# Constant products on TensorE in the waits of a router's chain, and another order of its transposes

## The edit

A helper `keep_busy(n)` is added, which issues n products of a constant (`ident`, stationary) with a constant (`ones`, read as 512 columns), float32, into PSUM bank 7; nobody reads the result. It is called with 3 between the transposes of tiles 2 and 3, with 5 after the last logits, with 2 after the position sums, with 2 after the first table and with 3 after the second. In `route` the transposes of tile 3 now stand ahead of the logits of tile 2. Before the first constant products TensorE waits until VectorE has read bank 7 (`op_v` at 8).

```diff
--- before.py
+++ after.py
@@ -1527,17 +1527,32 @@
                     if st in (TURN_AFTER, TURN_AFTER + 1):
                         x_transpose(2 * layer + 1, st - TURN_AFTER)
 
+            def keep_busy(n):
+
+                for _ in range(n):
+                    t_.matmul(ps[:, 7, :].rearrange("p (a n) -> p a n", a=4), ident[:, :], ones[:, :].unsqueeze(1).to_broadcast([P, 4, P]),
+                              start=True, stop=True)
+
             def route(layer):
                 pe.wait_ge(op_v, layer * 2 * TT + 5)
-                for t in range(TT):
-                    if t >= 2:
-                        x_transpose(2 * layer + 1, t)
+
+                def logits(t):
                     pe.wait_ge(xT_a, layer * TT + t + 1)
                     pe.wait_ge(xT_v, layer * TT + t + 1)
                     for k in range(KD):
                         ins = t_.matmul(ps[:, 4, t * E:(t + 1) * E], xT[:, k, t * P:(t + 1) * P], rw[:, k, :],
                                         start=(k == 0), stop=(k == KD - 1))
-                ins.then_inc(rt_mm, 1)
+                    return ins
+
+                logits(0)
+                logits(1)
+                x_transpose(2 * layer + 1, 2)
+                pe.wait_ge(op_v, layer * 2 * TT + 8)
+                keep_busy(3)
+                x_transpose(2 * layer + 1, 3)
+                logits(2)
+                logits(3).then_inc(rt_mm, 1)
+                keep_busy(5)
                 pe.wait_ge(pick_v, 1 + layer)
 
                 t_.matmul(ps[:, 5, 0:(TT + 1) * E], before[:, :], both[:, :, :], start=True, stop=False, skip_group_check=True)
@@ -1545,6 +1560,7 @@
                     ins = t_.matmul(ps[:, 5, (u + 1) * E:(TT + 1) * E], ones_b[:, :], both[:, u, :].unsqueeze(1).to_broadcast([P, TT - u, E]),
                                     start=False, stop=True, skip_group_check=True)
                 ins.then_inc(pos_mm, 1)
+                keep_busy(2)
 
             def token_sums(where, group):
 
```

## What the kernel has to compute

```python
s = sigmoid(t @ router_w)                       # t: 512 tokens x 1024, router_w: 1024 x 16
sb = s + router_bias
g_score = top_k(sb.reshape(-1, 4, 4), 2)[0].sum(-1)
g_sel = top_k(g_score, 1)[1]                    # one group of four experts
e_sel = top_k(where(e_mask, sb, -inf), 2)[1]    # two experts of that group
gw = take_along_axis(s, e_sel, 1); gw = gw / gw.sum(-1)
# each expert's tokens: h = silu(x @ w_in[:, :512]) * (x @ w_in[:, 512:]);  y = h @ w_out  (times gw, summed by token)
x = layer_norm(alpha * x + y)
```

## Baseline

| what | value |
|---|---|
| time, median of 3 runs | 1492.48 us (1488.99 to 1496.05) |
| profiled execution: time, span | 1485.81 us, 1484.1 us |
| TensorE (PE) busy | 1255.8 us, 85% |
| VectorE (DVE) busy | 992.3 us, 67% |
| ScalarE (ACT) busy | 744.1 us, 50% |
| GpSimd (POOL) busy | 107.7 us, 7% |
| mean granted TensorE clock | 0.916 |
| chain that ended last, by engine | PE 69%, DVE 14%, ACT 6% |
| TensorE clock in the span's slices 10 to 14 of 40 | 9, 6, 6, 8, 9 tenths |

### Its profile

The page is one execution under the profiler, slowest core; times in us unless marked ns, Lnnn a source line. Parts: engine busy times, 40 slices in busy tenths (PEclk is TensorE's granted clock), DMA queues, the critical chain, the costliest instruction groups (busy, mean ns, idle before and its releaser), DMA issues.

```text
span 1484.1 us, 16247 instructions
## 1 busy us (share of the span) xinstructions
PE 1255.8 (85%) x5769; PEld 998.2 (67%) x5769; DVE 992.3 (67%) x1036; ACT 744.1 (50%) x889; POOL 107.7 (7%) x153
## 2 busy tenths in 40 slices
PE   4999999788657999999917999999856799999980
PEld 4878778456546788888715787766644688888860
DVE  2133342566477888888754878776656788888857
ACT  2113332343235677777513767547322577777750
POOL 0001101000010000000030000000011000000003
PEclk8999999999668999999957999999966899999995
DMA  9321111000657899999940210100066699999944
GB/s 312 116 85 58 57 57 57 29 0 0 226 185 269 322 412 397 412 395 404 345 147 29 86 53 33 56 31 0 1 227 250 223 358 412 400 403 404 388 162 170
DMA packets 98943, 295.68 MB, mean 199 GB/s; under 512 B 6948, under 2 KB 33572, under 8 KB 98886
## 3 DMA queue, kind: packets, MB, share of 16 engines
q1 hardware_dynamic: 87366, 252.96, 45.6%
q0 software_dynamic: 6912, 25.17, 4.5%
q10 hardware_dynamic: 4608, 16.78, 2.8%
HBM read 271.82 MB, written 23.07 MB: 199 GB/s over the span
## 4 chain that ended last, share of the span: by engine, by line
PE 69%; DVE 14%; ACT 6%; issue 3%; POOL 2%; DMA 2%; SPq 1%; ACTq 1%; POOLq 0%; DVEq 0%
PE ps L1389 20%; PE ps L1391 19%; PE ps L1390 19%; DVE wl L1130 3%; ACT wh L687 3%; PE ps L1570 2%; PE ps L1444 2%; ACT arena L675 2%; DVE wl L980 1%; POOL arena L549 1%; DVE stats L955 1%; PE ps L1384 1%; PE ps L1467 1%; POOL rstd L492 1%; PE ps L1456 1%
## 5 line engine op out<-in xcount | busy, mean ns | idle before, releaser
L1130 DVE TENSOR_TENSOR xl<-ring,xh 128x2048 fp32r<-128x2048 f32 x128 | 292.5, 2285 | 29.1 <-ACT xh L687 28.8
L687 ACT CAST xh<-ring 128x2048 fp32r<-128x2048 f32 x128 | 244.0, 1908 | 43.4 <-PE ps L1391 42.2
L1130 DVE TENSOR_TENSOR wl<-ring,wh 128x2048 fp32r<-128x2048 f32 x64 | 146.6, 2291 | 59.6 <-ACT wh L687 58.0
L1389 PE MATMUL ps<-xh,xgTh 128*128 128x512 f32 x376 | 155.2, 413 | 25.9 <-DVE xl L1130 15.6
L687 ACT CAST wh<-ring 128x2048 fp32r<-128x2048 f32 x64 | 122.3, 1911 | 64.6 <-PE ps L1391 47.4
L1390 PE MATMUL ps<-xh,xgTl 128*128 128x512 f32 x376 | 151.3, 402 | 0.0
L1391 PE MATMUL ps<-xl,xgTh 128*128 128x512 f32 x376 | 151.2, 402 | 0.0
L1389 PE MATMUL ps<-xh,wh 128*128 128x512 f32 x288 | 116.3, 404 | 3.5 <-DVE wl L827 3.4
L1391 PE MATMUL ps<-xl,wh 128*128 128x512 f32 x288 | 113.1, 393 | 0.0
L1390 PE MATMUL ps<-xh,wl 128*128 128x512 f32 x288 | 113.0, 393 | 0.0
L597 ACT CAST wh<-ring 128x1024 fp32r<-128x1024 f32 x44 | 45.6, 1047 | 128.0 <-PE ps L1391 113.6
(11 more groups left out here) (224 smaller groups left out, 2593.2 us busy)
## 6 DMA issues: line engine op xcount, KB each, us to landing
ring<-in_l_moe_w_in SPq DMA_DIRECT2D x128, 1024.0 KB, 7.4
ring<-in_l_moe_w_out SPq DMA_DIRECT2D x64, 1024.0 KB, 7.6
ring<-in_l_w_in SPq DMA_DIRECT2D x22, 1024.0 KB, 5.2
near<-arena ACTq DMA_DIRECT2D x32, 512.0 KB, 6.6
ring<-in_l_w_o SPq DMA_DIRECT2D x10, 1024.0 KB, 4.7
ring<-in_l_mem_wkv SPq DMA_DIRECT2D x4, 1024.0 KB, 12.4
rows<-xrow SPq DMA_DIRECT2D x8, 512.0 KB, 11.1
xrow<-in_x SPq DMA_DIRECT2D x4, 512.0 KB, 5.1
```

The lines of the kernel that those rows point to most:

```text
L687: a.copy(wq_h[q % 3], ring[:, slot_of(n), :]).then_inc(wq_a, 1)
L1130: v_.tensor_tensor(wq_l[q % 3], ring[:, slot_of(n), :], wq_h[q % 3].bitcast(F32), ALU.subtract).then_inc(chunks_used, 1)
L1389: t_.matmul(dst, hi, moving_hi, start=first, stop=False)
```

## Expected

The router's serial chain of TensorE, VectorE and ScalarE was taken to hold back the expert products in each layer; with the clock rising in about two cases of three, 4.5 us a layer, 9 us in both: 1492.5 to 1483.5 us, range 1477.0 to 1490.0.

## Timing with the edit

The edit saved 0.83% of the run time.

The changed kernel took 1479.80 us (median of 5 runs, 1476.29 to 1481.51) against 1491.24 us of the kernel before beside it: a ratio of 0.9917, with a 95% interval of 0.9894 to 0.9940, or 11.4 us less by the medians. In the profiled execution PE is busier than before and the clock of the slices around both routers is higher (slices 11 to 13, and 30 and 31, counted from 1); in slices 8, 14 and 28 it is a tenth lower. From the page: the span, the busy time of PE, the granted clock by slice, the chain that ended last.

A forecast was written before the change was run, and what follows sets the result against it.

The forecast's parts named there:

- the mean over two cases: Router, both layers: clock rising in about two cases of three, taken as 4.5 us a layer, 9 us in both.
- The order: Router: tile 3's transposes ahead of tile 2's logits start at 393.2 us instead of 397.4 us; 1.8 us a layer.
- The copies of tile 2: Router: claimed long done by the time the logits of both tiles start in the new order.
- Both parts together: Router: new order plus a risen TensorE clock; the chain ends near 398.0 us, 5.7 us earlier.
- The logits were sized at 3.7 us: Router, tiles 2 and 3: if the clock rises, the logits cost 3.7 us after transposes of 1.0 us.
- two cases in three: Router: chance given to TensorE's clock rising under the three products behind tile 2's transposes.
- The size of a constant product: Router fillers: estimated at 0.43 us of cadence, 0.85 us at half clock, from a 0.59 us duration.
- five need 4.3 us, the wait is 6.1 us, so they cost nothing: Router, other constant products: they fit into their waits at either clock; five need 4.3 us at half clock.
- the case where the clock stays at half: Router: constant products overrun, 2 us late at the pick, 1 us at each table; net 2 us lost a layer, 1496.5 us.
- The gain at the gathered rows' transposes: Router, the gather's transposes: a higher clock gives another 0.5 us.
- The gain in the first expert products: First expert products: what a higher clock gives is likely lost, since VectorE's splits of the weights limit them.

## Review

### Why the prediction was right on the sum, and where its steps missed

The forecast was 9 us less, about the mean over two cases: with TensorE's clock risen, 5.7 us a layer at the end of the logits (1.8 us of them by the new order of the transposes) and 0.5 us more at the gathered rows; with the clock at half, the order alone. Measured are 11.4 us less (1491.24 to 1479.80 us, ratio 0.9917, interval 0.9894 to 0.9940), inside the range of 1477 to 1490 us. Distances below are counted from the start of VectorE's last normalisation step of tile 2, the anchor, which stands ahead of everything that was changed in a layer's router.

**The main cause is the clock in the serial chain ahead of the sigmoid.** VectorE hands over tile 3 only 5.9 us after tile 2, and TensorE waited for most of that time; before the change it was granted 0.51 to 0.50 of its clock there, and stayed at that through the transposes, the logits and the tables and into the first expert products. Three constant products in that wait raised it while they ran (0.76 in the mean of the 7.2 us around them), so the eight transposes of tile 3 took 1.10 us instead of 1.97, and the logits of tiles 2 and 3 together 4.08 us instead of the 6.85 us that they took with the new order alone. With that order alone the kernel took 1487.53 us against 1489.09 (ratio 0.9978); with the order and these three constants, and none later, 1480.23 us (ratio 0.9934, interval 0.9914 to 0.9954). The changed kernel with all the constants stands at 0.9917. These three constants are the step that moves the time most, 0.44% of the 0.83%; the order has 0.22%, and the 0.17% left for the later constants is within the intervals.

**The clock falls under work that looks busy.** The logits of two tiles are 16 products of 16 columns, 32 records in the trace. Before, TensorE ran those of tiles 0 and 1 in 3.64 us at full clock without a gap, and 0.6 us later it was at half. With the new order alone the clock fell while they still ran, which made them 4.12 us long. The row, and the windows around the fall (stretch, length, busy time of PE, PEld, DVE, ACT, POOL, granted clock, DMA share, GB/s):

```profile
389.78 4.12 PE L1543 MATMUL ps<-rw,arena 128*128 128x16 f32 x32
...
389.78:392.70 2.92, 2.92 (x28) 2.92 (x27) 2.41 (x6) 0.00 (x0) 1.52 (x1) 1.00 0.59 133
392.80:393.90 1.10, 1.10 (x6) 0.99 (x5) 1.10 (x2) 0.00 (x0) 0.00 (x0) 0.50 1.04 428
```

Later in the same kernel TensorE ran eight transposes and 16 such products for 8.6 us back to back and never left half clock. The constant products with 512 columns had raised it before the third was done, in each of the ten routers that were profiled with them. Between the two kinds lie the operation, the columns of each product and its operands; which of these counts was not tried apart. One difference stands in the trace: under the logits of tiles 0 and 1 the changed kernel loads weights nearly all the time (PEld 3.54 of 3.64 us), under the three constants for 1.25 of 3.36 us. So a busy share near 1 on the profile's TensorE line doesn't show that the clock is kept; the granted clock does. The Trainium skill's page "TensorE: Matmul & The Clock Gate", Part 1, says that the clock gate has two states, half and full, and that activity, not a boost, releases the throttle. The trace agrees on the two levels, 0.50 and 1.00 in the stretches without a transition, and on a release under the constant products; under the 8.6 us of narrow work there was none.

**The order** was sized right: 1.8 us a layer forecast, 1.9 us measured at the sigmoid with it alone (15.85 us from the anchor instead of 17.7). By itself it gave 0.22% in the time, at the edge of what the runs resolve. The copies of tile 2 were called long done by the time of its logits; in the changed kernel VectorE's ended 0.4 us ahead of them.

**Both parts together** are worth nearly what was forecast for a rising clock: 5.7 us a layer at the end of the logits, 5.5 and 5.4 us measured at the sigmoid. The logits were sized at 3.7 us, as if the clock stayed up; it fell before they ended, and they took 4.08 and 4.21 us. The forecast took the rise for two cases in three; all ten routers of the five profiled executions with the first three constants show it.

**The size of a constant product was wrong by a factor of two.** It was taken from the 0.59 us that one record of a float32 product with 512 columns shows. But such a product leaves two records: 30 products are 60 records in the trace (PE has 5829 instructions instead of 5769), 0.43 us apart at full clock and 0.86 us at half. So one costs 0.86 or 1.7 us, not 0.43 or 0.85. The rows of the kernel before showed it too: the logits of two tiles are x32 there, and the code issues 16. The page "FP8 and Floating Point Precision" of the Trainium skill, section TensorE Precision Notes, says that true float32 makes four passes through the array; four times 512 columns at 2.4 GHz are 0.853 us, an estimate by that page, and the trace agrees with its two records 0.43 us apart.

**The step "five need 4.3 us, the wait is 6.1 us, so they cost nothing" fell with it.** The five took 7.48 us, and the position sums started 1.1 us after VectorE's pick had ended (411.18 against 410.10 us), 0.9 us of the gain lost. With the new order and the later constants, but without the first three, it was 0.7 to 1.1 us. With three constants behind the logits instead of five the sums were on time in both layers, but whether the kernel is faster for it (1473.05 us against 1479.11 us of the changed kernel beside it) is not resolved. The forecast had an overrun, of 2 us, only in the case where the clock stays at half, although by its own 0.85 us a product five would have ended in time there too; the overrun came although the clock rose. The first three ended in time in the changed kernel, since the clock rose under them (3.36 us for six records). Where it rose later under them, in the second router with no later constants and in that with three behind the logits, tile 3's transposes started 0.5 and 0.3 us late.

**The gain at the gathered rows' transposes** was forecast at 0.5 us a layer, and 0.9 us were measured: eight took 1.09 us instead of 1.97.

**The gain in the first expert products was called lost; whether there is one isn't settled.** VectorE's splits were to limit them at either clock. The distance to the last expert's row transposes fell by 6.9 and 6.4 us, against 5.5 and 5.3 us at the first product: another 1.4 and 1.1 us. But in a second profiled execution of the same kernel, where the first product of the first layer came 6.7 us earlier, it fell by 6.8 and 6.4 us, so only 0.1 us was added in that layer. Without the constants behind the logits that distance is 3.2 us longer in the first layer and 0.3 us shorter in the second, and with no constants at all it fell by 1.1 and 3.5 us for 1.9 us won at the first product. Where the clock's rises and falls happen to lie among the first experts moves it by a few microseconds either way, and the runs don't separate the two.

**Something was given back that no step foresaw.** In the first layer 6.9 us were won up to the last expert, and 4.0 us were left at the second router's anchor. The loss lies where the convolution of the second layer ends and the output projection begins: VectorE's steps 633 us behind the first anchor were still 7.1 us earlier than before, those 655 us behind it 4.3 us. There TensorE has a wait of 2.7 us in all eight profiled executions. In two of them, both of the changed kernel, the clock fell in that wait and was at half for 6.8 us; in the other six it stayed up. The same 10 us, counted back from the second anchor, before and after (columns as above):

```profile
1013.10:1023.10 10.00, 7.30 (x32) 5.65 (x31) 8.48 (x12) 6.94 (x10) 0.00 (x0) 1.00 0.00 0
```

```profile
1014.80:1024.80 10.00, 7.30 (x20) 5.50 (x19) 5.55 (x9) 6.57 (x10) 0.00 (x0) 0.66 0.00 0
```

The code there is the same. With three constants behind the logits instead of five the clock was 1.00 there, and the distance from anchor to anchor 690.46 us instead of 693.05. That it depends on when the stage begins is argued, not shown.

So the mechanism was the one forecast, but that the sum came out near it is in part luck: the 0.9 us a layer lost to the overrun and the 2.9 us given back in the first layer stand against 0.4 us a layer more than forecast at the gathered rows and 1.1 to 1.4 us more among the first experts.

### What to carry to other kernels

Before filling a wait, look up the granted clock in the serial stage behind it. Here it was at half, the stage was short and made of dependent steps, and a dense filler in the wait just ahead of it paid; for the fillers behind it no gain in the time was shown. Size the filler from the distance between records of that very form, at half clock, and count how many records one product leaves; leave it shorter than the shortest wait, for what overruns lands on the critical chain. Order serial work by when its inputs are ready: that gave 1.9 us a layer at the sigmoid at half clock, and 1.2 to 3.0 us with the constants in place.

### What the hardware showed that was not expected

The time of a kernel scatters by 5 to 13 us with no change to it, and in the profiled executions some 4 to 6 us of such a difference come from one stage with many short waits, where the TensorE clock differs. It is the attention into the memory, well ahead of anything that was changed. Two profiled executions differ there so (kernel before, then the changed kernel, 260 to 320 us; stretch, length, busy time of PE, PEld, DVE, ACT, POOL, granted clock, DMA share, GB/s):

```profile
260.00:280.00 20.00, 15.31 (x59) 9.06 (x59) 10.68 (x18) 6.33 (x19) 1.17 (x4) 0.91 0.16 53
...
280.00:300.00 20.00, 14.83 (x57) 7.85 (x55) 11.12 (x18) 7.60 (x26) 2.70 (x7) 1.00 0.00 0
...
300.00:320.00 20.00, 15.06 (x62) 9.89 (x63) 10.70 (x14) 7.50 (x19) 2.48 (x6) 1.00 0.00 1
```

```profile
260.00:280.00 20.00, 15.31 (x46) 8.50 (x45) 9.61 (x17) 5.58 (x16) 1.17 (x4) 0.75 0.16 53
...
280.00:300.00 20.00, 16.42 (x64) 10.39 (x62) 9.32 (x14) 6.68 (x24) 2.06 (x4) 0.91 0.00 0
...
300.00:320.00 20.00, 16.97 (x52) 8.22 (x52) 8.75 (x15) 7.46 (x20) 3.18 (x8) 0.83 0.00 1
```

With 0.91, 1.00 and 1.00 granted in one and 0.75, 0.91 and 0.83 in the other, the anchor in the first router was reached at 386.07 us and at 391.80 us. At 253 us the changed kernel was still 0.4 us ahead, and at 315 us 5.7 us behind. This is why the profiled spans differ by only 4.8 us (1484.1 and 1479.3), though the medians differ by 11.4 us and the stretch from the first anchor to the end by 10.5 us. In all eight profiled executions the anchor lay between 385.67 and 392.69 us: near 386 us in the three with 0.91 granted from 260 to 280 us, and at 389.3 us or later in the five with 0.73 to 0.76. So a difference of a few microseconds between two spans says nothing until such a stretch is taken out.
